# A ring of thirteen weight chunks in place of twelve, in a hybrid mLSTM and attention layer

## What was changed

The ring gets a thirteenth place, 2 KB more in each partition. The list of all work is made with `NCHUNK`, so 13 loads stand ahead of the first matmul group in place of 12, and load number q takes the place of chunk q - 13 or so, one release earlier than before. `wl` is a load and `ws` a store. The second edit writes out the length of a list that has three members either way.

```diff
-NCHUNK = 12
+NCHUNK = 13
...
-            return xinv[...] if n < 4 else (CA + [rstd])[n - 4][:, :]
+            return xinv[...] if n < 4 else (CA[:3] + [rstd])[n - 4][:, :]
```

More of the change, by code:

```diff
@@ L1001, in yroom @@
             n = y - NY
-            return xinv[:, n // 2, (n % 2) * 512:(n % 2) * 512 + 512] if n < 4 else (CA + [rstd])[n - 4][:, :]
+            return xinv[:, n // 2, (n % 2) * 512:(n % 2) * 512 + 512] if n < 4 else (CA[:3] + [rstd])[n - 4][:, :]
         def rows_of(t, u):
```

## What the kernel has to compute

```python
h = rms_norm(x, norm_g)                                   # x: (16, 2048, 1024) prompt, (16, 16, 1024) sample
z = h @ w_in + b_in                                       # (…, 6664) columns
mq, mk, mv, mo, mz, mi, mf, aq, ak, av, az, gm, ga = split(z)
h_m = mlstm(silu(conv(mq, mk)), mv, mi, mf) * sigmoid(mo) # chunks of 64 tokens, carries C, n, m
h_a = band_attention(qk_norm(aq, ak), av)                 # own 64 tokens and the 512 before
mix = sigmoid(gm) * ((h_m * silu(mz)) @ w_bm) + sigmoid(ga) * ((h_a * silu(az)) @ w_ba)
y   = x + mix @ w_out
```

## The kernel as it stood

| | us |
|---|---|
| three timed executions | 1231.65, 1233.44, 1234.82 |
| median | 1233.44 |
| the profiled execution, its own time | 1233.1 |
| its span on the slowest core (the others from 1226.6) | 1231.6 |
| PE busy | 1180.6 (96%) |
| DVE, ACT, POOL busy | 865.1, 753.1, 327.1 |
| chain that ended last, by engine | PE 75%, DVE 13%, issue 6%, ACT 3%, DMA 1% |
| median from issue to landing: first loads, stores, later loads | 10.5, 7.7, 3.8 |

### Its profile

One profiled execution on the slowest core, in us unless ns is written; L12 is line 12 of the kernel. 1 busy time (PEld: TensorE's weight loads), 2 busy tenths in 40 slices (PEclk: granted clock), 3 DMA queues, 4 the chain that ended last, 5 costly groups with the idle time before them and its releaser, 6 DMA issues.

```text
span 1231.6 us, 29206 instructions; the slowest of 8 cores (1226.6 to 1231.6 us)
## 1 busy us (share of the span) xinstructions
PE 1180.6 (96%) x8674; PEld 599.5 (49%) x8674; DVE 865.1 (70%) x1687; ACT 753.1 (61%) x1561; POOL 327.1 (27%) x556
## 2 busy tenths in 40 slices
PE   4789999999999999999999999999999999999998
PEld 2344555454444554445544454445544455445553
DVE  4778878546885679836897478846797468875535
ACT  4766866646666576566665475666656667667430
POOL 4224432443211322123221222123221222131313
PEclk9988999999999999999999999999999999999999
DMA  9996996997756557574645656465654646466473
GB/s 189 199 227 141 212 192 156 195 268 187 223 164 182 161 154 217 159 227 140 196 155 172 205 146 212 132 191 156 187 174 150 181 130 212 148 217 197 138 233 117
DMA packets 117639, 222.91 MB, mean 181 GB/s; under 512 B 13984, under 2 KB 15792, under 8 KB 117232
## 3 DMA queue, kind: packets, MB, share of 16 engines
q1 hardware_dynamic: 102000, 192.98, 51.1%
q0 software_dynamic: 14736, 26.80, 14.1%
q10 hardware_dynamic: 752, 1.27, 0.4%
HBM read 205.47 MB, written 40.17 MB: 199 GB/s over the span
## 4 chain that ended last, share of the span: by engine, by line
PE 75%; DVE 13%; issue 6%; ACT 3%; DMA 1%; DVEq 1%; POOL 0%; POOLq 0%; SPq 0%; ACTq 0%
PE ps_B L1060 40%; PE ps_B L1236 9%; PE ps_B L1070 8%; PE ps_B L1248 6%; DVE sb_CA L1611 5%; PE ps_B L1161 3%; PE ps_B L1177 2%; DVE sb_qkT L1621 2%; PE ps_B L1043 1%; PE ps_B L1081 1%; DMA sb_scr<-x_p 1%; PE ps_B L1119 1%; DVEq L746 1%; PE ps_B L1224 1%; DVE sb_ybuf L1834 1%
## 5 line engine op out<-in xcount | busy, mean ns | idle before, releaser
L1060 PE MATMUL ps_B<-sb_hT,sb_ring 128*128 128x512 bf16 x2816 | 662.8, 383 | 2.7 <-DVE sb_hT L1522 1.5
L1060 PEld LDWEIGHTS ps_B<-sb_hT,sb_ring 128*128 128x128 bf16 x2816 | 265.0, 99 | 303.2 <-issue 16.4
L1454 ACT ACTIVATE sb_PT<-ps_B 128x512 bf16<-128x512 f32 x280 | 149.4, 601 | 63.5 <-PE ps_B L1161 59.0
L1611 DVE SCALAR_TENSOR_TENSOR sb_CA<-sb_zr,sb_cpack,sb_CA 128x512 f32<-128x512 bf16 x192 | 149.8, 780 | 21.6 <-POOL sb_zr L1882 6.3
L1970 POOL TENSOR_TENSOR sb_mixT<-sb_scr 128x512 bf16<-128x512 f32 x60 | 77.6, 1293 | 228.2 <-DVE sb_scr L1827 199.0
L1394 ACT ACTIVATE sb_thg<-ps_B,sb_bfm_h 128x512 bf16<-128x512 f32 x120 | 82.5, 694 | 67.0 <-PE ps_B L1060 64.2
L1070 PE MATMUL ps_B<-sb_ring,sb_hT 128*128 128x512 bf16 x512 | 121.6, 381 | 1.2 <-DVE sb_hT L1522 1.1
L1248 PE MATMUL ps_B<-sb_ring,sb_mixT 128*128 128x512 bf16 x512 | 120.0, 379 | 1.9 <-POOL sb_mixT L1970 0.9
L1827 DVE SCALAR_TENSOR_TENSOR sb_scr<-sb_thg,ps_B 128x512 f32<-128x512 bf16 x116 | 76.4, 683 | 37.0 <-PE ps_B L1236 33.9
L1936 POOL TENSOR_TENSOR sb_rho<-sb_wcol,sb_mhalf 128x4 f32<-128x4 f32 (+1 forms) x34 | 41.4, 1217 | 208.4 <-DVE sb_wcol L1746 189.0
L1361 ACT ACTIVATE sb_qsq<-ps_B,sb_cpack 128x512 bf16<-128x512 f32 x64 | 43.8, 685 | 62.6 <-PE ps_B L1060 62.4
(11 more groups left out here) (262 smaller groups left out, 1747.0 us busy)
## 6 DMA issues: line engine op xcount, KB each, us to landing
sb_ring<-wscr SPq DMA_DIRECT2D x460, 256.0 KB, 3.8
sb_ring<-w_all POOLq DMA_DIRECT2D x84, 256.0 KB, 10.5
wscr<-sb_ring SPq DMA_DIRECT2D x68, 256.0 KB, 7.7
sb_xin<-x_p SPq DMA_DIRECT2D x30, 512.0 KB, 5.0
sb_ybuf<-x_p SPq DMA_DIRECT2D x56, 256.0 KB, 4.0
y_p<-sb_ybuf SPq DMA_DIRECT2D x56, 256.0 KB, 2.9
v_p<-sb_stage SPq DMA_DIRECT2D x8, 256.0 KB, 2.9
k_p<-sb_KTr POOLq DMA_DIRECT2D x2, 1024.0 KB, 5.9
```

Source lines behind the costliest of these rows:

```text
L1060: i = pe.matmul(tokens(bank(s)[:, 0:NT], t), lhsT=wv[:, kc, :], rhs=hT_of(t, kc), start=(kc == 0), stop=(kc == 7))
L1454: act.activation(out=PT[:, o:o + 512], in_=bank(s, n)[:, :], func=AF.Exp, scale=0.125) \
L1611: dve.scalar_tensor_tensor(out=acc, in0=zr[z][:, jt:jt + 512], scalar=cw[:, ch * 4 + jt:ch * 4 + jt + 1], in1=acc, op0=ALU.mult, op1=ALU.a ...
```

## Timing with the edit

About level: a run takes 0.25% more time than it did.

The kernel with thirteen places takes 1236.80 us (median of 8 executions) against 1233.01 us of the kernel with twelve: ratio 1.0025, 95% interval 1.0015 to 1.0035, so about 3.1 us slower. The ratio is taken from the fast executions alone, as one of the eight of each kernel ran in a slower state; the two medians over all eight lie 3.8 us apart. The profiled execution took 1236.9 us (before: 1233.1), with a span of 1235.3 us on its slowest core, number 4.

A forecast was written before the change was run, and what follows sets the result against it. The prediction took TensorE to bound the kernel, busy for 1180.6 of 1231.6 us. It summed 1233.4 less 0.4 to about 1233.0 us, no measurable change, with a range of 1229.0 to 1236.5.

The forecast's parts named there:

- no wait for chunks could be removed: TensorE's list of waits has none on a DMA, so the removable wait on the path is 0 us.
- what TensorE, VectorE and ScalarE execute, and its order: Across the kernel, the orders of these three engines stay as they were; only the queues of GpSimd and SyncE move.
- the step from loads that are issued one release earlier, in the same number and with the same bytes, to a change of the queues that is worth 0 to 1 us: In GpSimd's and SyncE's queues, each load goes out about 2 us earlier, counts and bytes unchanged; gain 0 to 1 us.
- up to 1 us gained because less waiting in SyncE lets inputs arrive earlier: In the first stretches, SyncE's 97.2 us of waits for first loads shorten, sometimes bringing the next tile's input earlier; 0 to 1 us.
- The way to the slower side: At the start, the thirteenth load delays first stores and inputs by 1.35 us; some 5 us, 1238 us; slower-by-over-0.3% chance 0.13.
- Its second part: A lengthened wait drops the clock once or twice more; a chunk's group takes 3.57 us, not 1.89, for about two groups each.

## Review

### Why the prediction was wrong

- **The time.** No measurable change was forecast, 1233.0 us; the kernel came out 3.1 us slower, ratio 1.0025 with an interval of 1.0015 to 1.0035. That is clear of the noise, and the median of 1236.8 us lies above the 1236.5 us at which the range ended. That it still lies within 0.3% of the old time, as the forecast held likely, is luck: a loss of 5.7 us and a gain of 1.9 us, neither of which was in the forecast as it came, partly cancel.

- **The main cause.** The thirteenth place moves every chunk load by one step in the list of all work, and whether a load belongs to GpSimd (first use, from the f32 weights) or to SyncE (repeat, from the scratch copy) goes with its number. So at the step in front of the first output group, at about 289 us, SyncE gets a chunk load that it did not have there. It waits with that load until a TensorE group has ended, and the reload of the residual input, which stands behind it in the list, goes out late. VectorE then waits for the reload (7.3 us on the slowest core), TensorE for VectorE (3.0 to 4.8 us on the eight cores), and the clock falls from 2.4 to 1.2 GHz behind that. The stretch takes 24.0 us in place of 18.3. With the reload put ahead of that load, thirteen places took 0.9990 of the old time (0.9978 to 1.0001) and the stretch 18.6 us; with twelve places and the reload held for the same group, 1.0039 (1.0024 to 1.0054).

- **Right in its outcome, not for every core: no wait for chunks could be removed.** The forecast read one core, on which TensorE waited for no chunk. On five of the other seven it waited for a first load once, near 36 us, for 1.1 to 2.1 us; with thirteen places six cores still did, for 0.2 to 2.0 us. By 90 us the kernels are level (TensorE's 450th weight load starts at 89.9 us before and 89.8 us after). From 355 to 1069 us, the steady part, they differ by 0.2 us in 713. No gain from depth can be seen.

- **Right: what TensorE, VectorE and ScalarE execute, and its order.** Their lists are identical.

- **Wrong: the step from loads that are issued one release earlier, in the same number and with the same bytes, to a change of the queues that is worth 0 to 1 us.** This step put the exchange of places in the two lists at nothing; it cost 5.7 us at one place and gave 1.9 us at another. I treated the change as a shift in time of one stream. There are two streams, on two engines that do other work in order, and the shift exchanges loads between positions in them. A load with its wait in front is a barrier for whatever stands behind it in that list (SyncE issued nothing from 280.3 to 289.0 us on the slowest core). I looked at the counts (84 and 460 loads) and not at who holds which step.

- **Half right: up to 1 us gained because less waiting in SyncE lets inputs arrive earlier.** SyncE's waits for first loads did shrink, from 94.7 to 102.1 us in all on the eight cores to 78.0 to 92.0, but no time came of it by 90 us. There was a gain, 1.9 us between 90 and 115 us, by the same exchange in the other direction: a load that waited for TensorE left GpSimd's list in front of the second sample stream's state update (L1916), and the update ran 1.7 us earlier against TensorE's work and no longer beside VectorE's scaling of the next input (L1507), which took 0.74 us in place of 1.91. With twelve places and only that load put behind the update, the kernel took 0.9983 of the old time (0.9973 to 0.9993). The Trainium skill (SBUF — State Buffer, section on the two separate sides) says that GpSimd and VectorE, the latter in a 2-port mode or with two SBUF inputs, share a pair of SBUF ports, which the one that starts first holds for its whole instruction while the other one blocks. The trace agrees in size: L1507 is longer by 1.16 us where it runs beside L1916, and L1916 lasts 1.06 us. It does not agree in order: L1507, which was held up, is recorded 0.29 us ahead of L1916, though GpSimd's recorded times are rough. The runs show that the order in the list makes the difference; that it is the port is the page's account.

- **The way to the slower side was named with the wrong trigger.** It put the cost at the start, where one more load enters full DMA engines: there the kernels are within a microsecond of each other (at 65 us the median over the cores differs by less than 0.1 us). Its second part held: a new wait is followed by matmul groups at the low clock, 3.62 us in place of 1.89, and the stretch grows by 5.7 us where the wait is 3.7 us in the median.

- **Why the late reload is also slow.** Issued by 286 us the reload of the residual input lands after 3.9 to 5.7 us with twelve places; issued at 286 to 290 us it lands after 7.9 to 9.7 us with thirteen, and issued at 286 to 292 us after 7.0 to 9.5 us with twelve and the reload held. So the depth does not explain it. At that time GpSimd issues four first loads (285.8 to 289.5 us on core 4). That these slow it is likely and was not tried by itself; a chunk load directly ahead of it makes no difference in the time (1.0024 of the old time with that load behind the reload, 1.0025 with it in front). The Trainium skill (DMA: Bandwidth & Descriptors, rules for kernel authors) advises to issue a DMA early and to wait for it late. The trace agrees: issued near 278 us the reload's 256 KB left TensorE no wait, and issued near 289 us they left it waiting for up to 4.8 us.

The loss of 5.7 us and the gain of 1.9 us leave 3.8 us, read from one profiled execution of each kernel; the timed difference is 3.1 us. The gap between the two is smaller than what the cores of one kernel differ by in a single stretch (29.6 to 31.6 us from 159 to 190 us before the change), and its cause stays open.

### What to carry to other kernels

When a buffer count is changed in a kernel whose transfers stand in the instruction lists of several engines, list for each queue what stands in front of every transfer and operation that another engine needs, before and after: here the exchange of positions cost and gave more than the depth did. Issue a transfer whose data is wanted at a fixed time ahead of any refill that has to wait for a release. An unchanged number of transfers and bytes does not show this.

### What was unexpected in the hardware

- A VectorE operation of 0.74 us (128x1024, f32 to bf16) took 1.9 us in every core when a GpSimd operation of 1.06 us on 128x516 f32 ran beside it; the median of the 28 executions between the same two tensors on a core is 0.75 us. A second such meeting stands near 995 us in every core of both kernels, with 1.46 us (core 1 of before):

```profile
994.91 1.04 POOL L1916 TENSOR_TENSOR sb_C_f<-sb_C_f,sb_gcols 128x516 f32<-128x516 f32 x1
995.05 1.46 DVE L1507 TENSOR_SCALAR sb_xs<-sb_xin,sb_rsx 128x1024 bf16<-128x1024 f32 x1
```

  Beside a GpSimd operation on 16x516 bf16 that started 0.03 us behind it (near 102 us with thirteen places) it kept its 0.75 us. Near 104 us of before, TensorE's waits behind the long operation were longer than after the change (1.18 us in place of 0.46), and in four cores the clock fell behind them.
- The clock can fall behind waits that look harmless. Before the change, core 1 waited 0.38 and 1.18 us near 105 to 107 us, with only small matmuls (128x16 to 128x129) around them, and the next group of eight took 3.59 us in place of 1.89; four of the eight cores kept their clock in the same place. Near 297 us it fell behind waits of 3.0 to 4.8 us in all eight cores with thirteen places, and behind waits of 1.7 to 4.2 us in four of eight with twelve places and the reload held.
